# The last gate of a two-layer decoder trunk: one full-precision product becomes three rounded passes, and the end goes in three pieces

## What was changed

The gate's weights and turned h are split in two. ScalarE writes the high parts of the eight weight blocks before h2 is turned (to `g1_near` and `g1_keys`, in memory that the keys and the queries' input have left), GpSimd subtracts to make the low parts of the first six blocks and VectorE those of the last two, in place of the raw weights. ScalarE's copies of turned h now round to the high part, and VectorE makes the low part. TensorE makes three passes of eight blocks, high by high, low by high, high by low, each over columns 0 to 511, 512 to 767 and 768 to 1,023. Sigmoid, multiply, add and store follow in the same three pieces, each as soon as its own last product is done.

```diff
+G1_POOL = 6
+OUT_CUT = ((0, BANK), (BANK, BANK + BANK // 2), (BANK + BANK // 2, D))
...
-        hT = at("hT", [P, KT, P], F32, H_AT + 8 * KB)
+        hT_hi = at("hT_hi", [P, KT, P], F32R, H_AT + 8 * KB)
...
+        g1_near = at("g1_near", [P, KT // 2, D], F32R, U_AT + KT * ROW + 4 * KB)
+        g1_keys = at("g1_keys", [P, KT // 2, D], F32R, U_AT)
+        hT_lo = at("hT_lo", [P, KT, P], F32R, U_AT + 16 * KB)
...
-        GATE1 = (bank(3), bank(7))
+        GATE1 = (bank(3), bank(7), bank(6))
...
-            for h in range(2):
-                sp.wait_ge(res_ready, h + 1)
-                sp.dma_start(out[:, h * BANK:(h + 1) * BANK], res[:, h * BANK:(h + 1) * BANK]).then_inc(out_done, 16)
+            for i, (a, b) in enumerate(OUT_CUT):
+                sp.wait_ge(res_ready, i + 1)
+                sp.dma_start(out[:, a:b], res[:, a:b]).then_inc(out_done, 16)
...
+            for k in range(G1_POOL):
+                pool.wait_ge(*g1_hi_done(k))
+                pool.tensor_tensor(g1_part_lo(k), g1_raw(k), g1_part_hi(k).bitcast(F32), ALU.subtract).then_inc(w_split, 1)
...
-            for h in range(2):
+            def gate_pass(i, k, x, w, start=False, stop=False):
+                a, b = OUT_CUT[i]
+                return pe.matmul(GATE1[i][:, 0:b - a], x[:, k, :], w(k)[:, a:b], start=start, stop=stop,
+                                 skip_group_check=True)
+
+            for i in range(len(OUT_CUT)):
                 for k in range(KT):
                     pe.wait_ge(hT_ready, k + 1)
-                    last = by_rows(hT[:, k, :], AT1["gate", k], GATE1, k == 0, k == KT - 1, (h,))
-            last.then_inc(g1_ready, 1)
+                    pe.wait_ge(*g1_hi_done(k))
+                    gate_pass(i, k, hT_hi, g1_part_hi, start=k == 0)
+            for i in range(len(OUT_CUT)):
+                for k in range(KT):
+                    pe.wait_ge(*turned_lo_done(k))
+                    gate_pass(i, k, hT_lo, g1_part_hi)
+            for i in range(len(OUT_CUT)):
+                for k in range(KT):
+                    pe.wait_ge(*g1_lo_done(k))
+                    last = gate_pass(i, k, hT_hi, g1_part_lo, stop=k == KT - 1)
+                last.then_inc(g1_ready, 1)
...
+            act.wait_ge(gemm_done, BLOCKS)
+            act.wait_ge(k_ready, PAIRS)
+            act.wait_ge(sc_ready, HEADS * GROUPS)
+            for k in range(KT):
+                act.wait_ge(*w1_in(AT1["gate", k]))
+                act.activation(g1_part_hi(k), g1_raw(k), ACT.Copy).then_inc(w_hi_act, 1)
+
             act.wait_ge(h2_turned, 1)
             for k in range(KT):
-                act.activation(hT[:, k, :], H2_T[:, k * P:(k + 1) * P], ACT.Copy,
+                act.activation(hT_hi[:, k, :], H2_T[:, k * P:(k + 1) * P], ACT.Copy,
                                scale=vec(V_PLE + KT + k)).then_inc(hT_ready, 1)
...
-            for h in range(2):
-                if h == 0:
-                    act.wait_ge(w1_used, len(ORDER1))
-                else:
-                    act.wait_ge(g1_ready, 1)
+            for i, (a, b) in enumerate(OUT_CUT):
+                act.wait_ge(g1_ready, i + 1)
                 tables(SIGMOID)
-                act.activation(gate1[:, h * BANK:(h + 1) * BANK], GATE1[h], ACT.Sigmoid,
+                act.activation(gate1[:, a:b], GATE1[i][:, 0:b - a], ACT.Sigmoid,
                                scale=hroot[:, 1:2]).then_inc(g1_sig, 1)
...
+            for k in range(KT):
+                dve.wait_ge(hT_ready, (k // 4 + 1) * 4)
+                dve.scalar_tensor_tensor(out=hT_lo[:, k, :], in0=H2_T[:, k * P:(k + 1) * P], scalar=vec(V_PLE + KT + k),
+                                         in1=hT_hi[:, k, :].bitcast(F32), op0=ALU.mult,
+                                         op1=ALU.subtract).then_inc(head_split, 1)
+            for k in range(G1_POOL, KT):
+                dve.wait_ge(*g1_hi_done(k))
+                dve.tensor_tensor(g1_part_lo(k), g1_raw(k), g1_part_hi(k).bitcast(F32), ALU.subtract).then_inc(head_split, 1)
+            for i, (a, b) in enumerate(OUT_CUT):
+                dve.wait_ge(g1_sig, i + 1)
+                dve.tensor_tensor(gate1[:, a:b], gate1[:, a:b], EMB[:, a:b], ALU.mult).then_inc(g1_mul, 1)
+                dve.wait_ge(g1_mul, i + 1)
+                dve.tensor_tensor(res[:, a:b], h2[:, a:b], gate1[:, a:b], ALU.add).then_inc(res_ready, 1)
```

More of the change, by code:

```diff
@@ L357, in build @@
         h2_square = at("h2_square", [P, D], F32, H_AT + 4 * KB)
-        hT = at("hT", [P, KT, P], F32, H_AT + 8 * KB)
+        hT_hi = at("hT_hi", [P, KT, P], F32R, H_AT + 8 * KB)
         gate1 = at("gate1", [P, D], F32, H_AT + 12 * KB)
         res = at("res", [P, D], F32, H_AT + 16 * KB)
+        g1_near = at("g1_near", [P, KT // 2, D], F32R, U_AT + KT * ROW + 4 * KB)
+        g1_keys = at("g1_keys", [P, KT // 2, D], F32R, U_AT)
+        hT_lo = at("hT_lo", [P, KT, P], F32R, U_AT + 16 * KB)
+        assert 20 * KB <= KT * ROW and KT * ROW + 20 * KB <= U_FREE - U_AT
+        W1R = at("W1R", [P, SLOTS1, S], F32R, W_AT)
         psum = ctx.enter_context(nc.psum_tensor("psum", [P, 8 * BANK], F32))
@@ L444, in w1_half, with g1_raw, g1_part_hi, g1_part_lo @@
             return home[:, h * half:(h + 1) * half, :]
+        def g1_raw(k):
+            return W1[:, W1_ORDER[(AT1["gate", k] - H_W1) % SLOTS1], :]
+        def g1_part_hi(k):
+            return (g1_near if k < KT // 2 else g1_keys)[:, k % (KT // 2), :]
+        def g1_part_lo(k):
+            return W1R[:, W1_ORDER[(AT1["gate", k] - H_W1) % SLOTS1], :]
+        def g1_hi_done(k):
+            return w_hi_act, FIRST_PARTS + len(ACT_HI) + k + 1
+        def g1_lo_done(k):
+            if k < G1_POOL:
+                return w_split, FIRST_PARTS + BLOCKS - len(HEAD_LOW) + k + 1
+            return head_split, len(HEAD_LOW) + KT + k - G1_POOL + 1
+        def turned_lo_done(k):
+            return head_split, len(HEAD_LOW) + k + 1
         row_in = [sem(f"row_in{k}") for k in range(KT)]
@@ L1620, in _ @@
             tables(SIGMOID)
-            for h in range(2):
-                if h == 0:
-                    act.wait_ge(w1_used, len(ORDER1))
-                else:
-                    act.wait_ge(g1_ready, 1)
+            for i, (a, b) in enumerate(OUT_CUT):
+                act.wait_ge(g1_ready, i + 1)
                 tables(SIGMOID)
-                act.activation(gate1[:, h * BANK:(h + 1) * BANK], GATE1[h], ACT.Sigmoid,
+                act.activation(gate1[:, a:b], GATE1[i][:, 0:b - a], ACT.Sigmoid,
                                scale=hroot[:, 1:2]).then_inc(g1_sig, 1)
-            act.wait_ge(out_done, 32)
+            act.wait_ge(out_done, 16 * len(OUT_CUT))
         @block.vector
```

## The program it belongs to

```python
def reference(x, p, norm_g, w_in_a, conv_w, conv_b, ln_g, ln_b, w_out_a,
              kv_norm_g, w_kv, k_norm_g, w_in_b, q_norm_g, w_out_b,
              ple_norm_g, w_ple_gate, w_ple_proj):
    ...
    for i in range(DEPTH):
        u = rmsnorm(x, norm_g[i])
        if i < N_A_LAYERS:
            ...
            h = x + mixer_a(u, w_in_a[j], conv_w[j], conv_b[j], ln_g[j], ln_b[j], w_out_a[j])
        else:
            ...
            h = x + mixer_b(u, w_in_b[j], q_norm_g[j], w_out_b[j], k_sh, v_sh, pos)
        ple_gate = jax.nn.sigmoid(rmsnorm(h, ple_norm_g[i]) @ w_ple_gate[i])
        h = h + ple_gate * (p[i] @ w_ple_proj[i])
        ...
        x = h
    return x
```

## The kernel as it stood

| | |
|---|---|
| median of 3 runs | 985.4 us |
| the profiled execution's own time | 984.51 us |
| its span, slowest core (core 0) | 982.7 us |
| spans of the eight cores | 980.0 to 982.7 us |
| granted TensorE clock | 0.999 to 1.0 of full speed |
| TensorE busy | 957.5 us, 97% of the span |
| ScalarE idle before the copies of turned h | 10.52 us, from 953.14 to 963.66 |
| GpSimd busy from 924.0 us on | 0 us |
| gate products, 16 of 128x512 | 964.08 to 978.10 us |
| first of the gate's sigmoids | 971.25 us |
| data read between 954 and 960 us, and between 960 and 964 us | 253 GB/s and 14 GB/s |

### Its profile

How to read it: one execution, slowest core, us unless ns; L and a number is a source line. 1 busy time by engine, 2 the same in 40 slices (tenths; PEclk the granted TensorE clock), 3 DMA queues, 4 the chain that set the end, 5 groups by cost and what they waited for, 6 DMA issues and landing times.

```text
span 982.7 us, 13229 instructions; the slowest of 8 cores (980.0 to 982.7 us)
## 1 busy us (share of the span) xinstructions
PE 957.5 (97%) x5008; PEld 831.6 (85%) x5008; DVE 693.2 (71%) x923; ACT 467.8 (48%) x640; POOL 656.6 (67%) x540
## 2 busy tenths in 40 slices
PE   8999999999999999999999999999999999999997
PEld 7687888788788788999999999999877998777763
DVE  6986999999999999999797111267620075699851
ACT  7565446446446446653684000332230334777732
POOL 2058889889889889986996555279465257887400
PEclk9999999999999999999999999999999999999999
DMA  9413112112112112136666222122131213557371
GB/s 255 127 25 98 44 43 80 44 43 79 43 44 79 44 43 80 51 101 198 193 194 200 86 65 65 43 65 91 51 108 65 65 43 105 171 175 217 106 237 42
DMA packets 35519, 96.04 MB, mean 98 GB/s; under 512 B 3584, under 2 KB 12416, under 8 KB 35456
## 3 DMA queue, kind: packets, MB, share of 16 engines
q1 hardware_dynamic: 32144, 86.74, 29.2%
q10 hardware_dynamic: 3312, 8.46, 2.4%
HBM read 88.89 MB, written 6.29 MB: 97 GB/s over the span
## 4 chain that ended last, share of the span: by engine, by line
PE 50%; DVE 28%; POOL 10%; issue 7%; ACT 4%; DMA 1%; SPq 0%; DVEq 0%; ACTq 0%; POOLq 0%
PE psum L775 36%; DVE psum L1767 15%; PE psum L964 7%; POOL part L674 5%; PE psum L1094 3%; POOL W_lo L637 2%; POOL W_lo L640 2%; DVE prob L1951 2%; PE psum L796 1%; DVE W_lo L2033 1%; ACT W_hi L1174 1%; DMA W_raw<-in_w 1%; DVE Y L1771 1%; DVE XN L1648 1%; DVE R L1674 1%
## 5 line engine op out<-in xcount | busy, mean ns | idle before, releaser
L775 PE MATMUL psum<-U,W_hi 128*128 128x512 f32 (+1 forms) x1528 | 375.8, 368 | 7.0 <-DVE glu L1746 2.9
L1767 DVE SCALAR_TENSOR_TENSOR psum<-glu,vecs,psum 128x720 f32<-128x720 f32 x351 | 341.4, 973 | 19.7 <-issue 7.5
L775 PEld LDWEIGHTS psum<-U,W_hi 128*128 128x128 f32 x1528 | 275.2, 188 | 50.7 <-DVE glu L1746 4.3
L640 POOL TENSOR_TENSOR W_lo<-W_raw,W_hi 128x256 fp32r<-128x256 f32 x232 | 208.1, 928 | 52.9 <-ACT W_hi L1174 50.3
L674 POOL TENSOR_TENSOR part<-part,prod 128x720 f32<-128x720 f32 x112 | 195.7, 1747 | 50.8 <-ACT prod L1268 39.4
L775 PE MATMUL psum<-U,W_lo 128*128 128x512 f32 (+1 forms) x764 | 217.8, 366 | 0.0
L775 PEld LDWEIGHTS psum<-U,W_lo 128*128 128x128 f32 x764 | 139.9, 188 | 19.9
L637 POOL TENSOR_TENSOR W_lo<-W_raw,W_hi 128x1024 fp32r<-128x1024 f32 x44 | 105.9, 2409 | 46.3 <-ACT W_hi L1174 46.3
L1268 ACT ACTIVATE prod<-glu,vecs 128x720 f32<-128x720 f32 x112 | 97.5, 891 | 44.2 <-POOL part L674 44.2
L775 PE MATMUL psum<-UK,W_hi 128*128 128x352 f32 x480 | 107.6, 324 | 0.7 <-issue 0.6
L775 PE MATMUL psum<-UK,W_lo 128*128 128x352 f32 x368 | 89.2, 324 | 0.0
(11 more groups left out here) (231 smaller groups left out, 1435.8 us busy)
## 6 DMA issues: line engine op xcount, KB each, us to landing
W_raw<-in_w SPq DMA_DIRECT2D x110, 512.0 KB, 3.5
W<-in_w SPq DMA_DIRECT2D x15, 512.0 KB, 4.9
H<-in_w SPq DMA_DIRECT2D x13, 512.0 KB, 5.1
z_dram<-TMP ACTq DMA_DIRECT2D x15, 352.0 KB, 2.6
XF<-in_xT SPq DMA_DIRECT2D x7, 512.0 KB, 10.0
H<-in_xkT SPq DMA_DIRECT2D x8, 352.0 KB, 6.7
H<-z_dram ACTq DMA_DIRECT2D x4, 352.0 KB, 5.5
H<-z_dram SPq DMA_DIRECT2D x4, 352.0 KB, 3.6
```

The lines of the kernel that those rows point to most:

```text
L640: last = pool.tensor_tensor(lo_of(n)[:, j, :], raw_of(n)[:, j, :], hi_of(n)[:, j, :].bitcast(F32), ALU.subtract)
L775: last = pe.matmul(acc[:, to:to + n_cols], w[:, n % PARTS, cols], xs, start=start and j == 0, stop=stop and j == 2)
L1767: dve.scalar_tensor_tensor(out=CONV, in0=src, scalar=vec(V_CW + c * TAPS + j), in1=CONV, op0=ALU.mult, op1=ALU.add).then_inc(conv_step, 1)
```

## Expected

TensorE's gate products were taken to bound the kernel; with rounded ones TensorE ends 2.4 us earlier, VectorE's queue 2.75 us earlier, the store stays. The sum: 985.4 - 2.8 = 982.6 us, range 981.4 to 984.2.

## Timing with the edit

Change in run time: -0.34%.

| | before | after |
|---|---|---|
| median | 985.4 us | 982.29 us |
| ratio | | 0.9966, 95% interval 0.9952 to 0.998 |
| profiled execution, its own time | 984.51 us | 981.64 us |
| its span, slowest core | 982.7 us | 979.8 us |
| first gate product to end of the last one, slowest core | 14.02 us | 11.88 us |

The change makes the kernel about 3.1 us faster by the medians, 0.3%: clear of the measurement's uncertainty (the interval of the ratio is 2.0 to 4.7 us), and far within 2%. The medians are over seven executions of each kernel, slow ones among them, and the ratio is of the fast ones alone, whose medians are 985.23 us before and 981.70 us after. The last two lines of the table are read from the chain of waits of every core. They are the sum of the change: 2.5 us less up to the last add, 0.3 us less behind it.

What follows compares the result with a forecast made beforehand.

Steps and rivals of the forecast that it cites:

- TensorE bounds the end: Gate products before the change: TensorE runs 16 full-precision products without a gap for 14.02 us once it has turned h.
- The rounded products cost 11.4 us, plus 0.2 for following ScalarE: Gate on TensorE: 24 products of 512 columns and 48 of 256 take 5.6 + 5.8 us, first pass some 0.2 more.
- The price at 512 columns: Gate passes on TensorE: a rounded product of 512 columns was priced at 1.40/6 = 0.233 us.
- The estimate of 0.12 us at 256 columns: Gate passes on TensorE: a rounded product of 256 columns, estimated from 0.233 us at 512 and 0.158 at 352.
- The preparation stays off the path: Before the third pass at 971.9: ScalarE's copies fit into 10.5 idle us, GpSimd's subtractions end near 969, VectorE's by then.
- VectorE's queue, not the last product, ends the kernel at 977.5: Tail: VectorE serves the first half, then does four operations of about 0.4 us, ending 2.75 us earlier than 980.25.
- the 1.2 us which the prediction gave a short piece without a queue: Tail behind the last product: shorter pieces should cut it from 2.1 to 1.2 us, but for VectorE's first half.
- The last store stays near 2.4 us: Behind the last add: the store that closes the span, 2.45 us before, was taken as nearly unchanged.

## Review

### Why the prediction was right

The prediction was 982.6 us from 985.4, and 982.29 us was measured. **The main cause of the 3.1 us is the form of the gate's products.** Sixteen plain 4-byte products of 512 columns took 14.02 us (0.876 us each) and stood alone on the path; three rounded passes take 11.88 us, and 11.41 us if they are cut into halves of 512 columns. With the passes alone, in halves, the stretch from the first gate product to the last add was 13.57 us on a second chip, against 16.17 us before the change. That is all of the 2.5 us that the full change takes from this stretch, and slightly more. With the cut alone it was 15.46 us, on the one core that kept the full clock. With one pass left out of the changed kernel it was 9.90 to 9.94 us instead of 13.70, less by the length of a pass (3.75 us).

The points one by one:

- *TensorE bounds the end.* Right. Its products run without a gap before and after, and leaving out a pass shortened the stretch one for one.
- *The rounded products cost 11.4 us, plus 0.2 for following ScalarE.* Right in kind, 0.28 us small: 11.88 us. The price at 512 columns was right (0.230 us in a row of eight). The estimate of 0.12 us at 256 columns held in the second pass, and the first pass had 0.128. The first eight products follow the copies at 0.27 us each and cost 0.31 us more than eight others, and the last product's own end adds 0.18 us that the sum left out. That the passes in halves took 11.41 us shows the price of the cut on TensorE: 0.47 us. In the later passes sixteen products of 256 columns take 1.91 us and eight of 512 take 1.81 us in halves.
- *The preparation stays off the path.* Right. On the slowest core ScalarE's copies ended 2.49 us before it was wanted, GpSimd's subtractions 3.9 us and VectorE's 1.6 us before the third pass. On core 6 the copies had 0.89 us to spare.
- *VectorE's queue, not the last product, ends the kernel at 977.5.* Right: the last add ended at 977.65. The last product was done at 975.83, and the tail was 1.82 us. With four fourths, where VectorE needs 0.84 us for each and gets one every 0.96 us, there is no queue and the tail is 1.40 us. That is also more than the 1.2 us which the prediction gave a short piece without a queue; as the queue ends the kernel here, that term did not enter the sum.
- *The last store stays near 2.4 us.* This term was missed by 0.3 us: from the last add to the end of the span it is 2.45 to 2.56 us with a last piece of 256 KB and 2.15 to 2.37 us with one of 128 KB. The passes in halves had 2.45 to 2.63 us, and two other kernels with fourths at the end 2.15 to 2.42 us, whether the piece before was 1.0 or 3.5 us ahead. The kernel without the third pass, also with 128 KB, had 2.18 to 2.40 us on six cores but 2.68 and 2.80 us on the other two. So it goes with the size of the last piece on nearly all cores; no run changed the store alone, and the two exceptions are not explained. The Trainium skill, "DMA: Bandwidth & Descriptors", section "Anatomy of one DMA — SWDGE (gpsimd) path", gives a constant part of about 2.0 us and a part of bytes over 436e9 per second; an estimate by it is about 0.3 us less for 128 KB less. These stores go out from SyncE and not from GpSimd, but the measured difference agrees.

So the number owes something to luck: the products were 0.28 us too short in the forecast and the store 0.3 us too long, and the two cancelled. Either alone would have left the time inside the stated range. On the slowest cores the measured terms add up: 2.14 us of products, 0.33 of tail, 0.30 of store and a first product that starts 0.13 us earlier are the 2.9 us between the two spans. The medians are 3.1 us apart; the rest is not resolved.

What the cut into a half and two fourths gives is small and comes from an unexpected side. It takes 0.33 us from the tail, costs 0.47 us on TensorE, and goes with a last store that is 0.28 us shorter: some 0.15 us in all. No whole time here can resolve that; it is read from the parts. The same cut on the plain products takes 0.7 us off the stretch, because there the pieces come 3.5 us apart and VectorE is always free.

That a plain product cost 0.876 / 0.230 = 3.8 times a rounded one of 512 columns is the root of the gain. The Trainium skill, "FP8 and Floating Point Precision", section "TensorE Precision Notes", says that true FP32 makes four passes through the array, the low by low one among them. The trace's 3.8 is close to that number, and three rounded passes leave one of the four out.

### What to carry to other kernels

At the end of a kernel, a plain 4-byte product that nothing overlaps is worth splitting if the engines that make the parts are idle before it: add up when each part is needed, when its engine is free and when the data for it arrive. The gain here was about a fifth of the products' time (2.6 of 14.0 us) in pieces of 512 columns, and less with narrower ones (2.1 us). Before cutting the last piece smaller, follow the engine behind: a shorter last piece helps only if the piece before has left that engine, so equal pieces that arrive no faster than it works them off beat a long one followed by short ones (13.32 against 13.70 us here). Price the cut on TensorE as well, where narrower products cost more in sum, and count the last store, which was 0.3 us shorter with half the bytes.

### What the runs showed of the hardware

The granted clock fell for short times in the last 20 us of cores whose mean over the span was 0.995 or more. On core 0 of the kernel with plain products in three pieces it was 0.83 from 970.0 to 977.5 us, while TensorE had been busy without a gap, and the products of the gate took 15.20 us instead of 14.05. On core 4 of the kernel without the third pass it was 0.81, as its windows show (length, then busy time and count of TensorE, of its weight loads, VectorE, ScalarE and GpSimd, then the granted clock, the DMA share and GB/s):

```profile
964.00:967.00 3.00, 3.00 (x17) 2.65 (x17) 2.62 (x9) 2.92 (x11) 3.00 (x2) 0.81 0.00 0
967.00:970.00 3.00, 3.00 (x17) 2.68 (x17) 2.79 (x2) 1.28 (x1) 0.58 (x1) 0.81 0.02 5
```

The other three cores of its die were at 0.81 over their gate products too. 0.81 of 2.4 GHz is neither full nor half of the clock. Four products of 512 columns took 1.05 us in this stretch and 0.91 us at 1.00. The Trainium skill, "TensorE: Matmul & The Clock Gate", section "Seeing it yourself", tells of a limiter that takes a whole die to 13/16 of the clock once three of its cores run dense products, and holds it while the load lasts; the level agrees with the 0.81 here. That it holds while the load lasts does not agree: core 4 runs dense products nearly all the time and had a mean clock of 0.995. One such fall cost the kernel of plain products in three pieces 1.15 us, more than the 0.7 us that its cut gives. So for an effect of this size the stretch itself has to be compared, at a known clock, beside the whole time.
